# More half-sized products in the input projection, and a new order of the attention steps' filler, in a two-layer diffusion trunk

**Trace summary.** The page is one execution under the profiler, slowest core; times in us unless marked ns, Lnnn a source line. Parts: engine busy times, 40 slices in busy tenths (PEclk is TensorE's granted clock), DMA queues, the critical chain, the costliest instruction groups (busy, mean ns, idle before and its releaser), DMA issues.

```text
span 1899.0 us, 22343 instructions
## 1 busy us (share of the span) xinstructions
PE 1777.8 (94%) x9262; PEld 1053.6 (55%) x9262; DVE 651.9 (34%) x1328; ACT 376.9 (20%) x853; POOL 330.0 (17%) x193
## 2 busy tenths in 40 slices
PE   6999999999999988788799999999999998888887
PEld 3595567999634333233266755689995343333323
DVE  2853354565411211111158433435643111121103
ACT  3223334101301010010132242340112110101002
POOL 2520006953100000000035100276610000000000
PEclk9999999999999999999999999999999999999999
DMA  9525152425999999999992244214378999999996
GB/s 386 202 92 223 66 221 80 178 89 211 363 419 427 428 427 428 428 428 428 405 392 100 89 183 177 100 45 177 134 293 342 428 428 428 427 428 426 428 429 269
DMA packets 55717, 553.19 MB, mean 291 GB/s; under 512 B 6080, under 2 KB 10560, under 8 KB 13632
## 3 DMA queue, kind: packets, MB, share of 16 engines
q1 hardware_dynamic: 51840, 549.13, 70.0%
q10 hardware_dynamic: 3776, 2.62, 0.4%
HBM read 547.54 MB, written 4.19 MB: 291 GB/s over the span
## 4 chain that ended last, share of the span: by engine, by line
PE 67%; DMA 30%; DVE 2%; issue 1%; SPq 0%; ACT 0%; DVEq 0%
PE psum L1403 17%; PE psum L1644 14%; DMA ring<-in_w_up 9%; DMA dense<-in_w_down 8%; PE psum L1152 8%; DMA ring<-in_w_gate 8%; PE psum L1154 7%; DMA dense<-in_w_gate 4%; PE psum L1161 4%; PE psum L471 2%; PE psum L1322 2%; PE psum L1111 2%; PE psum L1242 1%; PE psum L1606 1%; PE psum L1498 1%; DMA ring<-in_w_in 1%
## 5 line engine op out<-in xcount | busy, mean ns | idle before, releaser
L1644 PE MATMUL psum<-ring,dense 128*64 128x512 f32 x992 | 223.5, 595 | 34.0 <-DMA ring<-in_w_gate 19.0
L1644 PE MATMUL psum<-dense 128*64 128x512 f32 x704 | 159.2, 596 | 22.6 <-DMA dense<-in_w_gate 16.8
L1644 PEld LDWEIGHTS psum<-ring,dense 128*64 128x64 f32 x992 | 71.0, 137 | 177.3 <-issue 144.5
L1152 PE MATMUL psum<-hT,ring 128*128 128x384 f32 x464 | 153.4, 488 | 0.0
L2513 DVE TENSOR_TENSOR state<-state,psum 128x512 f32<-128x512 f32 x32 | 22.0, 689 | 369.7 <-PE psum L1644 331.7
L888 POOL TENSOR_TENSOR tmp<-square 128x384 f32<-128x384 f32 x5 | 5.0, 997 | 817.8 <-ACT square L1780 817.8
L1154 PE MATMUL psum<-ring,hT 128*128 128x512 f32 x288 | 126.5, 594 | 0.0
L1152 PEld LDWEIGHTS psum<-hT,ring 128*128 128x128 f32 x464 | 87.5, 190 | 60.8 <-issue 1.4
L1644 PEld LDWEIGHTS psum<-dense 128*64 128x64 f32 x704 | 50.5, 137 | 125.6 <-issue 92.2
L2088 ACT ACTIVATE kcT<-psum 32x512 f32<-32x512 f32 x60 | 35.2, 587 | 421.0 <-PE psum L1644 420.6
L2550 DVE COPY decays<-psum 16x512 f32<-16x512 f32 x60 | 41.3, 689 | 218.1 <-PE psum L1644 217.7
(11 more groups left out here) (329 smaller groups left out, 2725.1 us busy)
## 6 DMA issues: line engine op xcount, KB each, us to landing
ring<-in_w_in SPq DMA_DIRECT2D x60, 1024.0 KB, 10.4
dense<-in_w_gate SPq DMA_DIRECT2D x30, 2048.0 KB, 36.8
ring<-in_w_up SPq DMA_DIRECT2D x30, 2048.0 KB, 37.4
ring<-in_w_gate SPq DMA_DIRECT2D x30, 2048.0 KB, 36.4
wide<-in_w_up SPq DMA_DIRECT2D x22, 2048.0 KB, 37.9
dense<-in_w_down SPq DMA_DIRECT2D x20, 2048.0 KB, 40.3
ring<-in_w_mod SPq DMA_DIRECT2D x38, 1024.0 KB, 8.6
ring<-in_w_down SPq DMA_DIRECT2D x18, 2048.0 KB, 39.3
```

Source lines behind the costliest of these rows:

```text
L1152: last = M.matmul(psum[:, bank, 0:T], ring[:, n % RING, k, cols], hT[:, k, :], start=k == 0, stop=k == KD - 1)
L1644: last = M.matmul(psum[HALF * half:HALF * (half + 1), bank, :], lhsT(k), SPARE_BLOCKS[2 * kk + half] if spare else w[:, kk, half * SLAB:(h ...
```

**Old kernel.**

| | before |
|---|---|
| median of 3 runs (range) | 1902.43 us (1901.15 to 1903.16) |
| the profiled execution: time, span | 1900.78 us, 1899.0 us |
| busy in the span: PE, DVE, ACT, POOL | 1777.8, 651.9, 376.9, 330.0 us |
| granted PE clock, mean | 0.999 of full speed |
| HBM read | 547.54 MB, 291 GB/s over the span |

**Task.**

```python
h = _rmsnorm(x, norm_mix[l]) * (1.0 + m[1]) + m[0]
aq, ak, av, bq, bk, bv, cq, ck, cv, cg, gates = _split_projection(h, w_in[l])  # z = h @ w_in, ck scaled by 1/8
aq, ak = _axial_rope(aq, n), _axial_rope(ak, n)             # latent tokens only
a_o = _diff_output(_diff_attention(aq, ak + cache, av + cache, lam), diff_norm[l], lam_init)
b_o = _neighbourhood_attention(bq, bk, bv, cache_k, cache_v, rpb)   # context: _softmax_attention
c_o = _retention_output(_bidirectional_retention(cq, ck, cv, log_gamma, s_fwd, s_bwd), cg, ret_norm[l])
x = x + m[2] * _merge(gates, a_o, b_o, c_o, w_pa, w_pb, w_pc, w_out)
x = x + m[5] * _expert_choice_ffn(rmsnorm_mod(x), w_router, w_gate, w_up, w_down)
```

**Modification.**

- `PAIRED` makes slabs 1, 3, 4 and 6 pairs: eight pairs in a layer where there were four. Sums of the retention's keys no longer pass ACT's scaled read, so ACT scales CK by itself (`ck_scaled`), and PE waits for that before it transposes CK.
- `Z_AHEAD`: ahead of the attention PE does groups 0 to 3 and 8, then pairs 0 and 1 (slab 1, the keys) with nothing between their products, then groups 9 and 10. The slabs come in the order 0, 2, 1, 3, 4, 6, two mods, 5, 7. Pairs 0 and 1 use other PSUM banks.
- DVE rotates the four AQ chunks, then sums pair 0, rotates its two chunks, sums pair 1, rotates its two chunks. ACT's decay work is put around the pairs' copies.
- POOL: the window is added in four instructions of 128x512 for each bias table, one table ahead of the decay tables and one behind pair 3's sums; then pairs 4 to 7.
- A_FILL: pairs 2 to 7 in twelve steps, then two mods and group 19. B_FILL: groups 20, 21, 26 to 32 and the mods, with groups 27, 28 and 30 cut in halves over two steps (`z_begun`, `z_rest`).
- DVE's `finish_mods` (L2332) goes from ahead of the retention's first products to behind the second gate.

```diff
-FIRST_PAIRED, LAST_PAIRED = 3, 4
-Z_PAIRS = [(slab, p) for slab in (FIRST_PAIRED, LAST_PAIRED) for p in range(2)]
+PAIRED = {1: 12, 3: 4, 4: 16, 6: 20}
+Z_PAIRS = [(slab, p) for slab in PAIRED for p in range(2)]
+PAIRS_AHEAD = 2
...
-        Z_FIRST = 11
+        Z_AHEAD = [0, 1, 2, 3, 8, 9, 10]
...
-            return [[("pair", l, i), ("half", l, i)][h:h + 1] for i in range(len(Z_PAIRS)) for h in range(2)] + [[("z", l, 19 + t)] for t in range(3)] + [
-                [("mod", l, m[0]), ("mod", l, m[1])], [("modT", l, m[0]), ("mod", l, m[2])], [("modT", l, m[1]), ("modT", l, m[2])]]
+            steps = [[("pair", l, i), ("half", l, i)][h:h + 1] for i in range(PAIRS_AHEAD, len(Z_PAIRS)) for h in range(2)]
+            return steps + [[("mod", l, m[0]), ("mod", l, m[1])], [("modT", l, m[0]), ("modT", l, m[1]), ("z", l, 19)]]
...
-            steps = [[("norm", l, t), ("z", l, 22 + t)] for t in range(4)] + [[("z", l, 26)], [("z", l, 27)]]
-            steps += [[("z", l, 28), ("mod", l, m[3]), ("mod", l, m[4])], [("z", l, 29)], [("z", l, 30)], [("modT", l, m[3]), ("mod", l, m[5])],
-                      [("z", l, 31)], [("z", l, 32)]]
+            steps = [[("norm", l, 0), ("z", l, 20)], [("norm", l, 1), ("z", l, 21)], [("norm", l, 2), ("z", l, 26)], [("norm", l, 3), ("begun", l, 27)],
+                     [("rest", l, 27), ("mod", l, m[2])], [("modT", l, m[2]), ("begun", l, 28)], [("rest", l, 28), ("mod", l, m[3])],
+                     [("modT", l, m[3]), ("z", l, 29)], [("mod", l, m[4]), ("begun", l, 30)], [("rest", l, 30), ("modT", l, m[4]), ("mod", l, m[5])],
+                     [("modT", l, m[5]), ("z", l, 31)]]
             if len(m) == 7:
-                return steps + [[("modT", l, m[4]), ("mod", l, m[6])], [("modT", l, m[5]), ("modT", l, m[6])]]
-            return steps + [[("modT", l, m[4])], [("modT", l, m[5])]]
+                return steps + [[("mod", l, m[6]), ("z", l, 32)], [("modT", l, m[6])], []]
+            return steps + [[("z", l, 32)], [], []]
...
-        SLABS = [FIRST_SLABS[l] + [("w_in", j) for j in range(1, 6)] + [("mod", j) for j in DENSE_MODS[l][0:MODS_IN_A]]
-                 + [("w_in", 6), ("w_in", 7), ("mod", DENSE_MODS[l][3]), ("mod", DENSE_MODS[l][4]), ("w_in", 8)] + [("mod", j) for j in DENSE_MODS[l][5:]]
+        SLABS = [FIRST_SLABS[l] + [("w_in", j) for j in (2, 1, 3, 4, 6)] + [("mod", j) for j in DENSE_MODS[l][0:MODS_IN_A]]
+                 + [("w_in", 5), ("w_in", 7), ("mod", DENSE_MODS[l][2]), ("mod", DENSE_MODS[l][3]), ("w_in", 8)] + [("mod", j) for j in DENSE_MODS[l][4:]]
...
                     z_pair_weight_sums(0)
                     z_pair_weight_sums(1)
+                    pool.wait_ge(bias_in, at(bias_in, 32))
+                    add_window(0)
                     pool.wait_ge(decay_exp, at(decay_exp, 1))
...
-                    for b in bias:
-                        rows = b.rearrange("p h (r c) -> p (h r) c", c=GRID_W)
-                        G.tensor_tensor(rows, rows, c_("window").unsqueeze(1).to_broadcast([P, 32, GRID_W]), ALU.add).then_inc(bias_ready, 1)
                     z_pair_weight_sums(2)
                     z_pair_weight_sums(3)
+                    add_window(1)
+                    for i in range(4, len(Z_PAIRS) - 1):
+                        z_pair_weight_sums(i)
...
-                    for g in range(Z_FIRST):
+                    for g in Z_AHEAD[0:5]:
+                        z_group(layer, g)
+                    for i in range(PAIRS_AHEAD):
+                        z_pair(layer, i)
+                        z_half(layer, i)
+                    for g in Z_AHEAD[5:]:
                         z_group(layer, g)
...
+                    pe.wait_ge(ck_scaled, at(ck_scaled, 2))
...
-                    for g in range(Z_FIRST):
+                    for g in Z_AHEAD[0:5]:
                         read_z(layer, g)
-                        if g == 4:
+                        if g == 3:
                             decay_logs()
-                        if g == 5:
-                            decay_inside()
-                        if g == 6:
-                            decay_across()
+                    decay_inside()
+                    copy_z_first(layer, 0)
+                    decay_across()
+                    copy_z_first(layer, 1)
+                    for g in Z_AHEAD[5:]:
+                        read_z(layer, g)
...
+                    for c in range(4):
+                        rotate(c)
+                    for i in range(PAIRS_AHEAD):
+                        z_begin_sums(i)
+                        z_end_sums(i)
+                        dve.wait_ge(z_pair_summed, at(z_pair_summed, 4 * i + 4))
+                        rotate(4 + 2 * i)
+                        rotate(5 + 2 * i)
```

More of the change, by code:

```diff
@@ L291, in z_pair_banks @@
         def z_pair_banks(i):
-            a, b, c = [Z_PAIR_BANKS[(i + n) % 3] for n in range(3)]
+            banks = S + TR[1:] if i < PAIRS_AHEAD else Z_PAIR_BANKS
+            a, b, c = [banks[(i + n) % 3] for n in range(3)]
             return a, b, c, a
@@ L526, in build @@
         CHAIN_FILL = [chain_fill(l) for l in range(DEPTH)]
-        FILL = [x for l in range(DEPTH) for x in START_FILL[l] + [("z", l, g) for g in range(Z_FIRST)]
-                + [y for step in A_FILL[l] + B_FILL[l] for y in step if y[0] not in ("pair", "half")] + CHAIN_FILL[l]]
+        FILL = [x for l in range(DEPTH) for x in START_FILL[l] + [("z", l, g) for g in Z_AHEAD]
+                + [("z",) + y[1:] if y[0] == "rest" else y for step in A_FILL[l] + B_FILL[l] for y in step if y[0] not in ("pair", "half", "begun")] + CHAIN_FILL[l]]
         def f_of(kind, l, i):
@@ L926, in z_pair_weight_sums, with add_window @@
                         z_sum(sums[2], w[1][0], sums[1], ALU.subtract, z_sums - 1)
+                    def add_window(b):
+                        for part in range(4):
+                            rows = bias[b].rearrange("p h (r c) -> p (h r) c", c=GRID_W)[:, 8 * part:8 * (part + 1)]
+                            G.tensor_tensor(rows, rows, c_("window").unsqueeze(1).to_broadcast([P, 8, GRID_W]), ALU.add).then_inc(bias_ready, 1)
                     z_pair_weight_sums(0)
@@ L1166, in z_weights @@
                         slab, p = Z_PAIRS[i]
-                        return [[z_weight_quarter(layer, slab, p, kh, nh) for nh in range(2)] for kh in range(2)], Z_WEIGHT_SUMS[p]
+                        return [[z_weight_quarter(layer, slab, p, kh, nh) for nh in range(2)] for kh in range(2)], Z_WEIGHT_SUMS[i]
                     def z_pair(l, i):
@@ L1205, in fill @@
                         for kind, l, i in step:
-                            {"mod": mod_slab, "modT": mod_transposed, "z": z_group, "norm": a_norm, "pair": z_pair, "half": z_half}[kind](l, i)
+                            {"mod": mod_slab, "modT": mod_transposed, "z": z_group, "norm": a_norm, "begun": z_begun, "rest": z_rest, "pair": z_pair, "half": z_half}[kind](l, i)
                     if layer == 0:
@@ L1856, in read @@
                         for kind, l, i in step:
-                            {"mod": read_mod, "modT": read_modT, "z": read_z, "norm": read_norm, "pair": copy_z_first, "half": none_to_read}[kind](l, i)
+                            {"mod": read_mod, "modT": read_modT, "z": read_z, "norm": read_norm, "begun": none_to_read, "rest": read_z, "pair": copy_z_first, "half": none_to_read}[kind](l, i)
                     if layer == 0:
@@ L2186, in decays, with rotate @@
                         dve.wait_ge(decay_ready, at(decay_ready, 1))
-                    for c in range(8):
+                    def rotate(c):
                         if c == 2:
                             decays()
-                        dve.wait_ge(z_read, f_of("z", layer, c) + 1)
+                        if c < 4:
+                            dve.wait_ge(z_read, f_of("z", layer, c) + 1)
                         if c >= 2:
@@ L2358, in _ @@
                             head_done(m - 2)
+                        if m == 2:
+                            finish_mods(layer, 4, 9)
+                            finish_scale(layer, scale_ffn_all, slice(32, 40), slice(56, 64)).then_inc(mod2_ready, 1)
+                            dve.wait_ge(mod2_ready, at(mod2_ready, 1))
                         g = gate_e[m % 2]
```

70 lines of the change are left out of this document (42 added, 28 removed).

**After the run.** New time over old: 1.0084, so slower.

The kernel with the change takes **1918.13 us** (median of 4 runs, 1914.21 to 1920.52) where the kernel before takes 1901.79 (4 runs): ratio 1.0084, 95% interval 1.0065 to 1.0103. That is slower by 0.8%, as forecast in its direction, but by 16.3 us where 8 were forecast, and 0.1 us above the range. The profiled execution took 1920.52 us with a span of 1918.6, mean granted clock 0.993 (before 1900.78, 1899.0, 0.999). PE is busy 1778.8 us, as before; DVE 693.6 (+42), POOL 374.1 (+44).

What follows compares the result with a forecast made beforehand. PE bounds the stretches touched, with DVE, held by POOL, near the bound ahead of the scores. +8.1 + 2.6 - 4.9 + 3.2 - 1.5 = +7.5 us on 1900.78, forecast median 1910, range 1899 to 1918.

Steps and rivals of the forecast that it cites:

- Part 1: PE work removed: each new pair saves 1.22 us, four a layer, 9.8 us over two layers.
- Part 2: Ahead of layer 0's first scores: POOL holds DVE's rotations, the copy is done at 68.6 (stall 4.9 us); +8.1 us.
- The second gap: Layer 0, ahead of pair 1: PE waits 6.2 us for pair 0's first sum, behind rotations 2 and 3.
- The bound from DVE's total: Layer 0 ahead of the scores: DVE's work plus POOL's hold, about 57 us from 43.3, that is 100.
- Layer 1: Ahead of layer 1's first scores: no stall in pair 0, 5.7 us ahead of pair 1; +2.6 us.
- Part 3: First attention: four more pairs cost nothing, up to 1 us; slab 6's pairs save 4.9 us.
- part 4: Second attention: PE's 6.7 us with the smallest filler covers the softmax's 4.8; evenness gains and costs nothing.
- Part 5: First gate of layer 0 only: its slab comes late, waiting for group 32's place; +3.2 us (2.5 to 4).
- Part 6: `finish_mods` leaves the path to L1364, where PE waits 0.73 us; -1.5 us for both layers.
- (a): Ahead of the scores DVE keeps pace, 0.44 us an instruction beside POOL, with no stall; 1893 us, chance 0.15.
- (b): Ahead of the scores the copy's wait vanishes and pair 1's shrinks to 2 or 3 us; 1901 us, chance 0.18.
- (c): Attention stalls too, six bursts meeting maxima and normalisations, up to 1.5 us x 6; 1918 and more, chance 0.10.

Runs made afterwards that it cites:

- e10: The change with the edits of e1 and e4, and layer 0's last steps filled so group 29 comes one step later; 1897.7 us, ratio 0.9978.
- e8: The change with slab 1 in four whole groups, both windows behind the decay tables, and e10's ring order and last steps; 1897.2 us, ratio 0.9978.
- e1: The change with GpSimd's weight sums of pairs 2 and 3 first, windows and decay tables after DVE's eight rotations; 1903.7 us, ratio 1.0012.
- e11: The change with GpSimd's first window addition moved behind pair 3's weight sums, just ahead of the second; 1920.4 us, ratio 1.0095.
- e2: The change with DVE summing pair 0 before the decays and rotation 3, and ACT copying pair 0's first product before the decay logarithms; 1920.2 us, ratio 1.0098.
- e3: The change with extra matmuls nobody reads in PE's four idle stretches, to keep PE busy; 1914.2 us, ratio 1.0066.
- e9: The change with groups 27, 28 and 30 of the second attention whole again, each in one step; 1920.5 us, ratio 1.0099.
- e4: The change with layer 0's slab of group 32 and the modulation slab behind it swapped in the ring's order; 1913.6 us, ratio 1.0062.

**Why the prediction was half right.**

**Part 1** (a pair saves 1.22 us): D of e10 against e8 shows 2.4 for two. Right.

**Part 2, layer 0**: forecast +8.1, measured +8.7, of it +7.7 from the start of group 0. On the forecast's axis POOL's start, the 1.39 us an instruction and the copy held to within 0.5 us, and e1 and e11 show the mechanism by its removal and its move. The second gap did not: it was 2.2 us instead of 6.2. Half of the difference is DVE. Pair 2's weights had to wait for PE to finish pair 0 (the 1.16 us at 74.62), so rotation 3 was held for only a part and took 6.2 us instead of 8.3; the sum was there 2.2 us before its forecast. The other half is PE, which came 1.8 us later, since two products ran at the lower clock. With the x16 row behind the second gap the slow clock took 3.6 us. So that the sum came out within half a microsecond is in part luck: 4.2 us too much of gap stood against 3.6 of slow clock that it left out. The bound from DVE's total, given there as the independent one, is what decides, as e2 and e3 show by DVE's last rotation, which ends within about 1 us of the change's.

**Layer 1**: +2.6 against +5.6. The stall was 6.71 instead of 5.7. The forecast has slab 1 waiting there when the token sums end, but POOL waited 2.90 us for it:

```profile
995.32 1.26 POOL L910 TENSOR_TENSOR dense<-ring 128x512 f32<-128x512 f32 x1 [2.90 <-DMA ring<-in_w_in]
...
1008.39 5.34 DVE L2236 TENSOR_TENSOR tmp<-dense,const 32x256 f32<-32x256 f32 x4
```

`decays` ended 1.7 us sooner than forecast on the layer's own axis, though it was held to its last instruction (1.19 us for 128x8). Rotation 2 behind it then stood beside POOL's window and decay tables: rotations 2 and 3 took 13.7 us instead of 10.9. The other 1.9 us are the x16 row of 4.69, and e3 got them back.

**Part 3 and part 4**: this is the first term that failed, "Slab 6's pairs save 2 x 1.22 x 2 = **-4.9 us**" with "Four more pairs here instead of others: nothing". B without its gap fell by 0.5 us and E by 0.8: 1.3 instead of 4.9. Of the missing 3.6, 2.9 are the four small waits shown above (1.8 and 1.7 us against 0.3 in either layer): the first product behind the scores needs ACT's read of group 10, which before was done while PE waited for the rotations; the modulation's product behind the last pair needs that pair's last sum; a norm and a modulation come sooner after their makers. I had looked for POOL's bursts only. What each wait alone is worth was not tried. The prediction's own sign of being wrong, steps of the attention with gaps of their own, is thus there in small. Evenness earned half a microsecond a layer (e9), where the forecast had nothing.

**Part 5**: 3.98 against 3.2 us, within its bounds, and removed by the slot alone (e4). What it set off was not in the sum.

**Part 6**: the wait of 0.73 us is gone in both layers. In layer 1 the whole stretch F is no shorter for it (0.0 instead of -0.7), and where it went there was not tested.

**The step that failed** is in the part on what bounds the kernel: "The clock is 1.00 in all these windows, so it is no term." It was 1.00 because PE had no gap; the sum itself then put gaps of 3.2 to 6.2 us into it. The clock fell in them and cost 3.1 us at the gate and 1.9 in layer 1, 5.0 together; e3 got 4.2 of it back in C and D, and e4 the gate's 3.1 alone. With it and the attention's 3.6 us, 8.6 of the 12.1 us between the profiled execution and the sum are named; 1.0 is layer 1's stall, 0.8 the slab, 0.5 the start, 0.6 layer 0's stretch (1.0 more for its norm, 0.4 less for the rest), and the rest is spread over the long stretches.

**The rivals.** (a) is out: PE stalls in both layers. (b) had the copy's wait gone and 2 or 3 us ahead of pair 1; the second half is what layer 0 shows (2.24), but the copy's wait of 4.63 and layer 1's 6.71 are not, so (b) is out as a whole. (c), the attention stalling at its row maxima and normalisations, is not what happened in the change; it appears in e1 and e10, where POOL's windows stand beside the first attention, with 1.2 us.

**What to carry to other kernels.**

Before counting a saved matmul, add up what the engines that feed it must do by then: where DVE and GpSimd both read SBUF, count GpSimd's busy time as DVE's, and put GpSimd's work beside a time in which DVE has slack; moving it within the crowded stretch only moves the wait. If the sum has a gap of some 4 us on TensorE, price it at 1.4 to 1.8 times its length where TensorE is the bound behind it (the seven gates below); where another engine is the bound, the slow products may cost nothing more (stretch A). A ring's slot is a due time for the slab four places on, so check that slab's date whenever a group is moved.

**What the runs showed of the hardware.**

**A gap costs more than its length, and not the same each time.** Seven kernels had the gap ahead of the first gate, 3.86 to 4.64 us, and the gate then took 8.45, 6.94, 7.60, 6.84, 7.86, 7.75 and 8.06 us instead of 5.33: 1.5 to 3.1 us more. The longest gap was not the dearest. The Trainium skill, same page, section "HAM oscillation — how this bites in real kernels", tells of a kernel that pays for such waits again at every tile; here it is twice or three times a run, and in stretch A the payment is hidden.

**GpSimd is hardly slowed by what it holds up.** A weight sum takes 1.27 us alone and 1.44 with a DVE instruction let through, while DVE's goes from 0.44 to 1.39, and a `TENSOR_SCALAR` of 128x8 from 0.16 to 0.92 or 1.19.

**PE's speed feeds back.** Ahead of the scores a faster PE frees weights sooner, GpSimd starts on them sooner, and DVE is held longer (e3): the stretch keeps its length.
